# Cached keys read in a channel-first layout, two key buffers and four score banks, in the decode attention of a hybrid decoder step

## The chip, the cores and the metric

One core of a Trainium2 chip. The core has a matrix engine (PE, with its weight loads PEld), a vector engine (DVE), an activation engine (ACT), a general engine (POOL), and SP, which here only issues transfers; 16 DMA engines carry all transfers, whoever issues them. Engines run their own instruction streams and wait for each other on semaphores. The matrix engine reads SBUF and writes PSUM, eight banks of 512 floats per partition.

The metric is device microseconds (us) of one execution. Three runs of the kernel before gave a median of 1763.19 us (1763.14 to 1772.85).

## What is computed

One step of a two-layer decoder over a prompt of 256 tokens and 8 sampled sequences of 8 tokens each. The change lies in the second layer's sparse attention for the sampled sequences. Each of them has 2048 cached positions in 16 pages of 128 tokens, which a page table finds in a pool of 160 pages, and a window of 512 last rows. There are 4 key/value groups of 64 channels and 16 query heads.

```python
'cache_kv':     nrm(2, (n_pool, PAGE_SIZE, N_PAGED, N_KV, HEAD_DIM)),
'state_kv_win': nrm(4, (DEC_BATCH, wbuf, N_KV_ROWS - N_PAGED, N_KV, HEAD_DIM)),
...
past = cache_kv[page_table, :, c].reshape(Bd, past_len, N_KV, HEAD_DIM)   # c = 2: keys, c = 3: values
...
o_c, p_c = ...                                # attention over compressed block tokens
_, idx = lax.top_k(score, 16)                 # importance of 64-row blocks, from p_c
o_s = select_attend(q, qpos, idx, kb, vb, slopes)         # attention over the chosen blocks
o_w = window_dense(q, qpos, sh['kw'], sh['vw'], sh['kpos'], slopes)
o = gates[0] * o_c + gates[1] * o_s + gates[2] * o_w
```

All of it is in fp32. The kernel computes the scores of all 2048 cached positions and adds a large negative number where a block was not chosen.

## The kernel before

The step is a row of stages, most of them matrix products whose weights stream through two slab buffers. The change touches one stage, which follows the products for the queries (`q`) and ends where the output projection (`o`) begins. It has two parts. First the prompt's attention by pairs of heads (`pair_scores`, L893, to `pair_values`, L920), in whose last steps the work for sequence 0 is mixed in (`first_sequence`, L1034 on PE, L2063 on DVE). Then a loop over the 8 sequences, written out in full for every engine.

In the loop the queries of one sequence stand as 128 rows (16 heads by 8 tokens). One turn b does, in PE's order (L1083 to L1111):

- `score_pages(b, 0..3)` and `score_window(b)`, five chunks of 512 cached positions, then `score_new(b+1)` for the next sequence's new and compressed positions. `chunk` (L925) takes the two PSUM banks 2 and 3 in turn and waits before each chunk until DVE has taken the one before last (`s_biased`). A chunk is two fp32 products, which the trace shows as four records at L933.
- `values(b-1)` (L997): the probabilities of the sequence before times its window, compressed and page values, the pages in four groups (`V_loaded`), with `sum_heads(b+1)` (L990) before the last group. After each group `V_used` goes up, and POOL loads the next sequence's group into the same place (L573 to L576): four DMAs of a 128 KB page, in one buffer `vpg`.
- the turns. A score product needs keys with channels on partitions, but a page arrives with tokens on partitions. `turn_keys(b+1, g, q)` (L950) turns four 128x128 tiles into bank q with an identity matrix (L961); DVE copies bank 0 (`keys_out`, L2009, the copy is L2012) and ACT bank 1 (L1413, the copy is L1417) into `KTb`, for pages, or `KTw`, for the window. That is five groups, four of pages and one of the window, by two banks. Between them the probabilities of b are turned (`turn_pages`, `turn_new`, `turn_window`, L969) into banks 5 and 6, which ACT copies out (`probs_out`, L1427), and `importance(b+1)` (L995) and `turn_out(b-1)` (L1032).

DVE's order in turn b (L2098 to L2129): bias and maximum of each chunk (`page_scores`, `window_scores`, the operation is at L1957), softmax weights, the sum of the three branches for b-1 (`branches_out`, L2043 to L2047), the choice of blocks for b+1 (`importance`, `selection`), `heads_out(b-1)` (L2057), and the mask for b+1 in two halves (`kept_blocks`, L2037). `keys_out(b+1, g)` stands between these in five places. ACT does the exponentials, then `probs_out` and its own `keys_out` in turn.

SP issues the keys: for each group of four pages `load_group` (L333) reads four page numbers into registers and issues four DMAs of 128 KB (128 rows of 1 KB) into the only key buffer `kpg`, after the group before was turned (`kt_turned`, L458). After the 16 pages of b it loads the window of b, 1 MB in one DMA (`load_window`, L461), into one of two buffers. The values of the last sequence go into the key buffer (L481).

Of the kernel before, what the change touches and what calls it, by code (L numbers as in the profile page):

```python
# [65 lines left out]
def host_constants():  # L66
# [11 lines left out]
    r, pp = np.divmod(np.arange(WIN), P)  # L78
    dist = qpos - (PAST - WIN + pp * WR + r)[None]
# [83 lines left out]
def program(nc, ins, outs, where):  # L163
    with ExitStack() as ctx:
# [71 lines left out]
        def slab_views(*shape):  # L236
# [43 lines left out]
        kpg, vpg = pages  # L280
        qT = area(GF, 8192, KT, T)
# [9 lines left out]
        wst = [W[:, u, :].rearrange("p (r c) -> p r c", r=WR) for u in range(2)]  # L291

        SPh = area(SF, 3584, 4, 768)
        PTp = area(GF, 8192 + KT * T, 2, 2, 768)
        PC = area(SF, 0, 2, 256)
# [14 lines left out]
            p_weights p_scaled p_turned p_PT p_out o_evac pc_scores pc_centred pc_exp pc_scaled pc_turned pc_out attn_in kt_turned kt_out0 kt_out1  # L310
# [9 lines left out]
        K_loaded = [sem(f"K_loaded{g}") for g in range(NGRP)]  # L320
# [9 lines left out]

        cache = ins["cache_kv"]

# [10 lines left out]
        def sp_program(sp):  # L343
# [110 lines left out]
            def load_keys(b):  # L454

                for g in range(NGRP):
                    if b:
                        sp.wait_ge(m["kt_turned"], 10 * (b - 1) + 2 * g + 2)  # L458
                    load_group(sp, b, g, 2, kpg, K_loaded[g])

            def load_window(b):  # L461
                if b > 1:
                    sp.wait_ge(win_used[b % 2], b // 2)
                sp.dma_start(W[:, b % 2, :], ins["state_kv_win"][b].rearrange("(p r) c g d -> p (r c g d)", r=WR)) \
                  .then_inc(win_loaded[b % 2], 16)
# [10 lines left out]
            load_window(1)  # L476
            load_keys(1)
# [3 lines left out]
            for g in range(NGRP):  # L481
                sp.wait_ge(m["kt_turned"], 10 * (NB - 1) + 2 * g + 2)
                load_group(sp, NB - 1, g, 3, kpg, K_loaded[g])
# [98 lines left out]
        def pe_program(pe):  # L582
# [357 lines left out]
            def score_pages(b, g):  # L940
                for out in (m["kt_out0"], m["kt_out1"]):
                    pe.wait_ge(out, 5 * b + g + 1)
                chunk(NCHUNK * b + 1 + g, [(0, 512, b, lambda q: KTb[:, q, 512 * g:512 * g + 512])])

            def score_window(b):
                for out in (m["kt_out0"], m["kt_out1"]):
                    pe.wait_ge(out, 5 * b + 5)
                chunk(NCHUNK * b + 5, [(0, WIN, b, lambda q: KTw[:, q, :])])

            def turn_keys(b, g, q):  # L950

                if 2 * g + q > 1 or b:
                    pe.wait_ge(m[("kt_out0", "kt_out1")[q]], 5 * b + g)
                if g < NGRP:
                    pe.wait_ge(K_loaded[g], 64 * (b + 1))
                    tiles = [kpg[:, 4 * g + c, q * P:q * P + P] for c in range(4)]
                else:
                    pe.wait_ge(win_loaded[b % 2], 16 * (b // 2 + 1))
                    tiles = [wst[b % 2][:, c, q * P:q * P + P] for c in range(4)]
                for c, t in enumerate(tiles):  # L960
                    mm = pe.transpose(PS[q][:, c * P:c * P + P], t, ident)  # L961
                mm.then_inc(m["kt_turned"], 1)
# [34 lines left out]
            def values(b, between=None):  # L997
# [12 lines left out]
                for c in range(4):  # L1010
                    mm = value(1, 3 + c, P, wst[b % 2][:, c, 256:512], last=c == 3)
# [3 lines left out]
                for g in range(NGRP):  # L1015
# [3 lines left out]
                    elif b < NB - 1:  # L1019
                        pe.wait_ge(V_loaded[g], 64 * b)  # L1020
                    else:
                        pe.wait_ge(K_loaded[g], 64 * (NB + 1))
# [11 lines left out]
            def first_sequence(step):  # L1034
# [7 lines left out]
                for q in range(2):  # L1042
                    turn_keys(0, step, q)
# [33 lines left out]
            for q in range(2):  # L1077
                turn_keys(0, NGRP, q)
# [4 lines left out]
            for b in range(NB):  # L1083
# [25 lines left out]
                if not last:  # L1109
                    for q in range(2):  # L1110
                        turn_keys(b + 1, NGRP, q)  # L1111
# [21 lines left out]
        def act_program(act):  # L1133
# [279 lines left out]
            def keys_out(b, g):  # L1413

                act.wait_ge(m["kt_turned"], 10 * b + 2 * g + 2)
                dst = KTb[:, 1, 512 * g:512 * g + 512] if g < NGRP else KTw[:, 1, :]
                act.activation(dst, PS[1][:, :], ACT.Copy).then_inc(m["kt_out1"], 1)  # L1417

# [37 lines left out]
            for u in range(NH + 3):  # L1456
# [15 lines left out]
                if u >= NH:  # L1472
                    keys_out(0, u - NH)
            act.wait_ge(m["attn_in"], 1)
            heads_out(0)
            keys_out(0, NGRP - 1)
            keys_out(0, NGRP)


            for b in range(NB):  # L1480
                last = b == NB - 1
                exps(b, None if last else lambda: compressed_exp(b + 1))
                if not last:
                    heads_out(b + 1)
                    keys_out(b + 1, 0)
                probs_out(b, 0)
                for g in range(1, NGRP):
                    probs_out(b, g)
                    if not last:
                        keys_out(b + 1, g)  # L1490
                probs_out(b, 4)
                probs_out(b, 5)
                if not last:
                    keys_out(b + 1, NGRP)
# [19 lines left out]
        def dve_program(dve):  # L1514
# [445 lines left out]
            def new_scores(b):  # L1960
# [3 lines left out]
                bank = PS[2 + NCHUNK * b % 2]  # L1964
# [19 lines left out]
            def page_scores(b, g):  # L1984
# [3 lines left out]
                add_max(S[:, at:at + 512], PS[2 + i % 2], selb_kept[:, at:at + 512], peak[:, b % 2, g:g + 1]) \  # L1988
                    .then_inc(m["s_biased"], 1)

            def window_scores(b):
                i = NCHUNK * b + 5
                dve.wait_ge(m["s_scores"], i + 1)
                add_max(S[:, PAST:PAST + WIN], PS[2 + i % 2], cn("win_bias"), peak[:, b % 2, 6:7]) \
# [13 lines left out]

            def keys_out(b, g):  # L2009
                dve.wait_ge(m["kt_turned"], 10 * b + 2 * g + 1)  # L2010
                dst = KTb[:, 0, 512 * g:512 * g + 512] if g < NGRP else KTw[:, 0, :]
                dve.tensor_copy(dst, PS[0][:, :]).then_inc(m["kt_out0"], 1)  # L2012
# [50 lines left out]
            def first_sequence(step):  # L2063

                if step == 0:
                    new_scores(0)
                    keys_out(0, 0)
                    compressed_weights(0)
                if step in (1, 2):
                    keys_out(0, step)  # L2070
                if step == 3:
                    importance(0)
                    keys_out(0, step)
# [22 lines left out]
            keys_out(0, NGRP)  # L2096
            kept_blocks(1)
            for b in range(NB):  # L2098
# [15 lines left out]
                if not last:  # L2114
                    keys_out(b + 1, 0)
                if b:
                    branches_out(b - 1)
                if not last:
                    importance(b + 1)
                    keys_out(b + 1, 1)  # L2120
                    selection(b + 1)
                    keys_out(b + 1, 2)
                if b:
                    heads_out(b - 1)
                if not last:
                    kept_blocks(0)
                    keys_out(b + 1, 3)
                    kept_blocks(1)
                    keys_out(b + 1, NGRP)  # L2129
# [47 lines left out]

# [15 lines left out]
```

## Time and profile before

| | |
|---|---|
| median of three runs | 1763.19 us |
| span of the profiled execution | 1762.3 us |
| PE busy, share of that span | 1678.0 us, 95% |
| DVE / ACT busy | 1137.5 us, 65% / 713.9 us, 41% |
| the loop over sequences, first score chunk to last values | 1309.8 to 1474.9 us |
| one turn of the loop (turns 1 to 6) | 20.93 us |

Times within the trace are counted from the start of the span. "Busy" of PE is modelled: the products are pipelined, and a row of several counts from the first start to the last end. The chain of work that ended last follows the last instruction back to what released each piece, so its pieces add up to the time.

### The profile page before, as it was taken

To read this page: it belongs to the slowest core of one execution; us is meant where nothing else is said; L and a number is where in the kernel's file an instruction comes from. 1 tells how busy PE (TensorE), PEld (TensorE's weight loads), DVE (VectorE), ACT (ScalarE), POOL (GpSimd) and SP (SyncE) were. 2 spreads that over 40 slices of the span, in tenths; PEclk is the share of its full clock that TensorE was granted. 3 is DMA by queue.
4 is the path that set the end of the run, shared out by engine and by line. 5 is a ranking of instruction groups with operands and counts; after the bars stand their busy time and mean duration, and the time that the engine had idled before them with its cause. 6 is when DMAs were issued, how large, how long until landed. Compare 5 with 4: busy or idle time off the path is not lost.

```text
span 1762.3 us, 32831 instructions
## 1 busy us (share of the span) xinstructions
PE 1678.0 (95%) x11514; PEld 1552.9 (88%) x11514; DVE 1137.5 (65%) x2157; ACT 713.9 (41%) x1103; POOL 226.5 (13%) x339
## 2 busy tenths in 40 slices
PE   6999999899999979999998999999989998999998
PEld 5999999788788768999998999999767667999997
DVE  6666556589888677665554566554776665766654
ACT  4333334355555554333333333333555543433322
POOL 0000004054444300000000000000322440000000
PEclk9999999799999979999999999999799999999999
DMA  5556567244434554554579555557216776555543
GB/s 149 151 146 171 160 168 217 72 122 126 134 106 130 208 174 120 144 155 130 148 195 191 152 147 143 139 148 168 97 49 212 252 252 158 134 143 143 144 138 107
DMA packets 376386, 266.16 MB, mean 151 GB/s; under 512 B 30879, under 2 KB 361106, under 8 KB 375008
## 3 DMA queue, kind: packets, MB, share of 16 engines
q1 hardware_dynamic: 351824, 203.40, 41.9%
q0 software_dynamic: 16224, 57.48, 10.4%
q10 hardware_dynamic: 8256, 4.19, 1.6%
q8 instruction: 50, 0.82, 0.2%
q14 instruction: 32, 0.26, 0.0%
HBM read 261.37 MB, written 12.64 MB: 155 GB/s over the span
## 4 chain that ended last, share of the span: by engine, by line
PE 87%; DVE 7%; DMA 2%; ACT 2%; issue 1%; SPq 1%; DVEq 0%; ACTq 0%
PE PSA L590 24%; PE PSA L591 23%; PE PSA L592 23%; PE PSA L691 3%; PE PSA L1001 3%; PE PSA L933 2%; PE PSA L961 1%; DVE S_f32r L1531 1%; PE PSA L893 1%; DMA W<-in_w_kv 1%; PE PSA L786 1%; PE PSA L902 1%; PE PSA L920 1%; ACT S_f32r L1147 1%; DVE S_f L2012 1%
## 5 line engine op out<-in xcount | busy, mean ns | idle before, releaser
L590 PE MATMUL PSA<-H_f32r,S_f32r 128*128 128x320 f32 (+1 forms) x2080 | 688.2, 331 | 23.8 <-DVE H_f32r L1671 23.2
L592 PE MATMUL PSA<-H_f32r,S_f32r 128*128 128x320 f32 (+1 forms) x2080 | 672.3, 323 | 0.0
L591 PE MATMUL PSA<-H_f32r,S_f32r 128*128 128x320 f32 x1824 | 569.6, 312 | 0.0
L1531 DVE TENSOR_TENSOR S_f32r<-W,S_f32r 128x2048 fp32r<-128x2048 f32 (+1 forms) x178 | 365.1, 2051 | 128.6 <-ACT S_f32r L1147 121.2
L590 PEld LDWEIGHTS PSA<-H_f32r,S_f32r 128*128 128x128 f32 x2080 | 397.5, 191 | 35.5 <-issue 23.2
L1147 ACT ACTIVATE S_f32r<-W 128x2048 fp32r<-128x2048 f32 (+1 forms) x178 | 305.3, 1715 | 268.3 <-PE PSA L592 226.9
L592 PEld LDWEIGHTS PSA<-H_f32r,S_f32r 128*128 128x128 f32 x2080 | 397.2, 191 | 12.0
L591 PEld LDWEIGHTS PSA<-H_f32r,S_f32r 128*128 128x128 f32 x1824 | 347.7, 191 | 0.5
L591 PE MATMUL PSA<-G_f32r,S_f32r 128*128 128x320 f32 (+1 forms) x960 | 321.0, 334 | 0.0
L1180 ACT ACTIVATE tmp<-tmp 128x320 f32<-128x320 f32 x96 | 45.3, 472 | 443.1 <-DVE tmp L1608 443.1
L590 PE MATMUL PSA<-G_f32r,S_f32r 128*128 128x320 f32 x704 | 218.3, 310 | 0.9 <-DVE S_f32r L1531 0.9
L592 PE MATMUL PSA<-G_f32r,S_f32r 128*128 128x320 f32 x704 | 217.7, 309 | 0.0
L591 PEld LDWEIGHTS PSA<-G_f32r,S_f32r 128*128 128x128 f32 x960 | 182.4, 190 | 6.0
L1608 DVE TENSOR_TENSOR tmp<-PSA,stat 128x320 f32<-128x320 f32 x96 | 47.2, 492 | 184.0 <-PE PSA L592 183.1
L1778 DVE SCALAR_TENSOR_TENSOR H_f<-G_f,wdw,H_f 128x256 f32<-128x256 f32 x480 | 152.0, 379 | 0.0
L521 POOL DMA_INDIRECT G_f<-in_cache_kv,cslot x128 | 128.3, 1002 | 49.0 <-issue 35.8
L590 PEld LDWEIGHTS PSA<-G_f32r,S_f32r 128*128 128x128 f32 x704 | 132.2, 188 | 1.1 <-issue 1.1
L592 PEld LDWEIGHTS PSA<-G_f32r,S_f32r 128*128 128x128 f32 x704 | 132.1, 188 | 0.0
L1236 ACT ACTIVATE H_f32r<-PSA 128x512 fp32r<-128x512 f32 x128 | 76.7, 599 | 115.7 <-PE PSA L691 115.2
L1768 DVE TENSOR_TENSOR G_f32r<-PSA,H_f32r 128x512 fp32r<-128x512 f32 x128 | 88.3, 690 | 51.2 <-ACT H_f32r L1236 51.2
L691 PEld LDWEIGHTS PSA<-const,W 128*128 128x128 f32 x512 | 66.5, 147 | 22.2 <-issue 3.1
L691 PE MATMUL PSA<-const,W 128*128 128x128 f32 x512 | 80.4, 282 | 4.7 <-ACT W L1230 2.6
(255 smaller groups left out, 1562.9 us busy)
## 6 DMA issues: line engine op xcount, KB each, us to landing
W<-in_w_ff_in SPq DMA_DIRECT2D x176, 512.0 KB, 5.0
W<-in_w_ff_out SPq DMA_DIRECT2D x64, 704.0 KB, 4.7
G_f<-in_cache_kv SPq DMA_DIRECT2D x160, 128.0 KB, 2.7
G_f<-in_cache_kv POOLq DMA_DIRECT2D x96, 128.0 KB, 3.5
W<-in_w_pw SPq DMA_DIRECT2D x16, 512.0 KB, 5.3
W<-in_state_kv_win SPq DMA_DIRECT2D x8, 1024.0 KB, 6.1
out_win_sample<-in_state_kv_win POOLq DMA_DIRECT2D x1, 8064.0 KB, 9.4
W<-in_w_kv SPq DMA_DIRECT2D x6, 1024.0 KB, 5.2
```

Source lines behind the costliest of these rows:

```text
L521: pool.indirect_dma_start(out=STG[u][:, s, :], out_offset=None, in_=pairs, in_offset=bass.IndirectOffsetOnAxis(ap=cslot[:, 8 * u + s:8 * u ...
L590: pe.matmul(out, w[0], x[0], start=start, stop=False)
L591: pe.matmul(out, w[0], x[1], start=False, stop=False)
L592: return pe.matmul(out, w[1], x[0], start=False, stop=stop)
L691: tr = pe.transpose(PS[5 + c][:, g * n:g * n + n], RL[0:n, c, g * P:g * P + P], ident[0:n, 0:n])
L1001: mm = pe.matmul(PS[7][q * HD:q * HD + HD, branch * P:branch * P + P], PT[0:n, c * P + q * HD:c * P + q * HD + HD], v[:, q * P:q * P + P], ...
L1147: act.activation(flat_slab[u][HI][:, 0:ph.cols], flat_slab[u][RAW][:, 0:ph.cols], ACT.Copy) \
L1236: act.activation(self.RT[:, j % 2, c, 0:4 * n], PS[5 + c][:, 0:4 * n], ACT.Copy) \
L1531: dve.tensor_tensor(lo, raw, hi, ALU.subtract).then_inc(m["lo_ready"], 1)
L1608: dve.tensor_tensor(tmp[:, u, :], PS[2 * u + gate][:, 0:T], stat[:, 2, :], ALU.mult) \
L1768: dve.tensor_tensor(RTs[1][:, j % 2, c, 0:4 * P], PS[5 + c][:, 0:4 * P], RTs[0][:, j % 2, c, 0:4 * P], ALU.subtract).then_inc(m["rt_ready" ...
L1778: dve.scalar_tensor_tensor(o, x(b * TAPS_AT_ONCE + (a + 1)), wdw[:, bass.ds(b * (TAPS_AT_ONCE * KT) + (a * KT + KT + k), 1)], o, ALU.mult, ...
```

## The change

The host passes two more tensors, rearranged copies of inputs: `cache_keys`, each page's keys as 128 rows (two groups by 64 channels) of 2 by 128 tokens, and `win_cache`, for each sequence 128 rows with the window's keys in the same manner and its values as before. On the chip:

- The turns of keys on PE and both copies of them (`turn_keys`, `keys_out` on DVE and on ACT) are gone. The score products read the buffers that the DMA filled.
- There are two key buffers `KTS`: the old place, and the first half of the area `S`, in which `KTb` was. Keys of b go into buffer b mod 2 once the scores of b-2 have been made (`s_scores`). The first load into the second buffer waits for the last `q` slab (`slab_used`), which lay there.
- The score chunks take four banks, 0 to 3, and a chunk waits for DVE to have taken the fourth before it.
- Scratch areas of the prompt's attention (`SPh`, `PC`) move. The last sequence's values still go into the first key buffer.

The size of each DMA stays, and POOL's program is the same.

```diff
+        KTS = [area(a, 0, NPAGE, 2, PAGE) for a in (GF, SF)]
-        KTb = area(SF, 0, 2, PAST)
-        KTw = area(SF, 4096 + PAST + WIN, 2, WIN)
-        wst = [W[:, u, :].rearrange("p (r c) -> p r c", r=WR) for u in range(2)]
+        KTw = [W[:, u, 0:2 * WIN].rearrange("p (q t) -> p q t", q=2) for u in range(2)]
+        Vw = [W[:, u, 2 * WIN:].rearrange("p (r c) -> p r c", r=WR) for u in range(2)]
...
+        def score_bank(i):
+            return PS[(2 + i) % 4]
+        def load_keys_group(eng, b, g, loaded):
...
+                eng.dma_start(KTS[b % 2][:, 4 * g + k, :, :].rearrange("p q t -> p (q t)"),
+                              keys_cache[bass.ds(n, 1), :, :].rearrange("a p x -> p (a x)")).then_inc(loaded, 16)
...
             def load_keys(b):
                 for g in range(NGRP):
-                    if b:
-                        sp.wait_ge(m["kt_turned"], 10 * (b - 1) + 2 * g + 2)
-                    load_group(sp, b, g, 2, kpg, K_loaded[g])
+                    if b > 1:
+                        sp.wait_ge(m["s_scores"], NCHUNK * (b - 2) + g + 2)
+                    load_keys_group(sp, b, g, K_loaded[b % 2][g])
...
             load_window(1)
+            sp.wait_ge(m["slab_used"], PH["q"].end + CREDIT)
             load_keys(1)
...
             def chunk(i, mms):
-                if i > 1:
-                    pe.wait_ge(m["s_biased"], i - 1)
-                bank = PS[2 + i % 2]
+                if i > 3:
+                    pe.wait_ge(m["s_biased"], i - 3)
+                bank = score_bank(i)
...
             def score_pages(b, g):
-                for out in (m["kt_out0"], m["kt_out1"]):
-                    pe.wait_ge(out, 5 * b + g + 1)
-                chunk(NCHUNK * b + 1 + g, [(0, 512, b, lambda q: KTb[:, q, 512 * g:512 * g + 512])])
+                pe.wait_ge(K_loaded[b % 2][g], 64 * (b // 2 + 1))
+                chunk(NCHUNK * b + 1 + g, [(0, 512, b, lambda q: KTS[b % 2][:, 4 * g:4 * g + 4, q, :])])
...
                 if not last:
-                    turn_keys(b + 1, 0, 0)
-                    turn_keys(b + 1, 0, 1)
                     importance(b + 1)
-                turn_pages(b, 0)
-                for g in range(1, NGRP):
-                    if not last:
-                        turn_keys(b + 1, g, 0)
+                for g in range(NGRP):
                     turn_pages(b, g)
-                    if not last:
-                        turn_keys(b + 1, g, 1)
                     if b and g == 2:
                         turn_out(b - 1)
                 turn_new(b)
                 turn_window(b)
-                if not last:
-                    for q in range(2):
-                        turn_keys(b + 1, NGRP, q)
```

On PE, one turn of the loop from the last group of page values to the next scores stood like this before (L1001 values, L961 turns of keys, L995 importance, L969 turns of probabilities, L1032 the branches' sum, L933 scores):

```order
L1001 MATMUL PSA<-G_f 64x128 x8
L961 MATMUL PSA<-const,G_f 128x128 x8
L995 MATMUL PSA<-const,tmp 128x33
L969 MATMUL PSA<-const,S_f 128x128 x4
L961 MATMUL PSA<-const,G_f 128x128 x4
...
L1032 MATMUL PSA<-const,tmp 128x128
...
L969 MATMUL PSA<-const,S_f 64x128 x2
L969 MATMUL PSA<-const,S_f 128x128 x5
L961 MATMUL PSA<-const,W 128x128 x8
L933 MATMUL PSA<-S_f,WG_f 64x512 x10
```

And the same place now, where the lines are L998 for values, L992 importance, L966 turns of probabilities, L1029 the branches' sum, L946 scores:

```order
L998 MATMUL PSA<-G_f 64x128 x8
L992 MATMUL PSA<-const,tmp 128x33
L966 MATMUL PSA<-const,S_f 128x128 x12
L1029 MATMUL PSA<-const,tmp 128x128
L966 MATMUL PSA<-const,S_f 128x128 x4
L966 MATMUL PSA<-const,S_f 64x128 x2
L966 MATMUL PSA<-const,S_f 128x128 x5
L946 MATMUL PSA<-G_f,WG_f 64x512 x8
L946 MATMUL PSA<-W,WG_f 64x512 x2
```

The 40 turns of keys are gone from between the values and the scores, and the scores read the page buffer (here G) and the window's buffer W.

On DVE, from the branches' sum of one sequence to the next scores, before (L2012 the key copies, L2037 the mask):

```order
L2047 SCALAR_TENSOR_TENSOR tmp<-PSA,small,tmp 128x128
L2016 COPY imp<-PSA 128x30
...
L2012 COPY S_f<-PSA 128x512
L2025 MAX top<-imp 128x8
...
L2012 COPY S_f<-PSA 128x512
L2057 COPY H_f<-PSA 64x4x8 x4
L2037 TENSOR_TENSOR rows<-H_f,imp 128x1024
L2012 COPY S_f<-PSA 128x512
L2037 TENSOR_TENSOR rows<-H_f,imp 128x1024
L2012 COPY S_f<-PSA 128x512
```

And now (L1976 to L1990 the choice, L2017 `heads_out`, L1997 the mask, L1922 the scores):

```order
L2007 SCALAR_TENSOR_TENSOR tmp<-PSA,small,tmp 128x128
L1976 COPY imp<-PSA 128x30
L1978 MAX top<-imp 128x8
L1980 MATCH_REPLACE imp<-top,imp 128x33
L1985 MAX top<-imp 128x8
L1987 MATCH_REPLACE imp<-top,imp 128x33
L1990 TENSOR_SCALAR imp<-imp 128x33
L2017 COPY H_f<-PSA 64x4x8 x4
L1997 TENSOR_TENSOR rows<-H_f,imp 128x1024 x2
L1922 ISA S_f,peak<-PSA,rows 128x512
```

Four of the five copies stood here (the fifth stood ahead of the branches' sum); what is left keeps its order.

## Rows read from the trace of the kernel before

**Rows 1.** The page: span of the profiled execution.

```profile
span 1762.3 us, 32831 instructions
```

**Rows 2.** Chain over the stage (start us, us, what): six turns, and the first values.

```profile
1320.81 0.87 PE PSA L961 x8
...
1327.46 0.87 PE PSA L961 x8
1328.33 1.03 PE PSA L933 x4
...
1333.84 4.75 PE PSA L1001 x76
...
1453.89 1.03 PE PSA L933 x4
```

**Rows 3.** Chain over one turn: its lines' shares, and pieces in order of time.

```profile
by line: PE PSA L1001 27.5%; PE PSA L933 24.2%; PE PSA L961 13.8%; DVE S_f L2012 9.5%; DVE rows L2037 5.8%; DVE H_f L2057 3.6%; DVE S_f L1957 3.3%; issue 3.0%; PE PSA L969 2.1%; PE PSA L990 2.0%; DVE tmp L2045 1.7%; DVE tmp L2047 1.7%; DVE 
...
1349.26 1.03 PE PSA L933 x4
...
1353.24 1.53 PE PSA L933 x16
1354.77 4.75 PE PSA L1001 x76
...
1360.96 0.60 PE PSA L961 x4
```

**Rows 4.** Groups by line over the same turn: count, busy us, mean ns.

```profile
L961 PE MATMUL PSA<-const,G_f 128*128 128x128 f32 x32 | 4.8, 278 | 0.7 <-DVE S_f L2012 0.7
L1427 ACT ACTIVATE G_f<-PSA 128x512 f32<-128x512 f32 x5 | 3.0, 598 | 1.8 <-PE PSA L969 1.8
```

**Rows 5.** Timeline of PE, same turn: scores of the next sequence, last group of page values.

```profile
1354.12 0.43 PE L933 MATMUL PSA<-kT,WG_f 128*64 128x64 f32 x8
...
1359.86 1.09 PE L1001 MATMUL PSA<-G_f 128*64 128x128 f32 x16
```

**Rows 6.** Timeline of POOL and of SP: issuing values and keys.

```profile
1359.72 2.33 POOL L340 DMA_DIRECT2D G_f<-in_cache_kv  x4 [6.79 <-PE PSA L1001]
...
1370.78 2.33 POOL L340 DMA_DIRECT2D G_f<-in_cache_kv  x4 [1.36 <-issue]
...
1363.51 12.36 SPq L340 DMA_DIRECT2D G_f<-in_cache_kv  x16
1377.13 0.34 SPq L464 DMA_DIRECT2D W<-in_state_kv_win  x1
```

**Rows 7.** DMA, 1376 to 1378 us (queue: packets, MB, share), then 1345 to 1450 (issues).

```profile
q0 software_dynamic: 24, 0.05, 6.9%
...
G_f<-in_cache_kv POOLq DMA_DIRECT2D x81, 128.0 KB, 3.5
G_f<-in_cache_kv SPq DMA_DIRECT2D x80, 128.0 KB, 3.1
```

**Rows 8.** DMA, 1300 to 1345 us, where it is quieter: issues, us to landing.

```profile
G_f<-in_cache_kv SPq DMA_DIRECT2D x36, 128.0 KB, 2.2
```

**Rows 9.** Windows: length, busy us by engine, granted clock, DMA share, GB/s.

```profile
1349.19:1370.12 20.93, 19.51 (x193) 14.08 (x193) 14.29 (x49) 10.36 (x25) 8.64 (x17) 1.00 0.79 257
...
1365.00:1376.00 11.00, 10.25 (x77) 5.87 (x74) 8.88 (x21) 4.57 (x9) 4.97 (x10) 1.00 0.86 277
1379.00:1381.00 2.00, 2.00 (x34) 1.71 (x30) 0.66 (x4) 0.34 (x3) 0.35 (x1) 1.00 1.04 406
```

**Rows 10.** Windows as in rows 9, around PE's idle times.

```profile
1248.00:1251.00 3.00, 0.86 (x4) 0.40 (x3) 2.83 (x10) 0.75 (x4) 1.99 (x4) 0.88 0.15 60
1251.00:1263.50 12.50, 11.20 (x43) 7.39 (x44) 8.06 (x22) 8.30 (x31) 4.87 (x12) 0.50 0.00 0
...
1309.80:1330.00 20.20, 15.11 (x108) 9.54 (x107) 15.77 (x45) 10.96 (x26) 0.00 (x0) 1.00 0.32 96
...
1478.50:1484.60 6.10, 4.51 (x17) 4.54 (x18) 4.76 (x12) 4.79 (x9) 0.00 (x0) 0.54 0.79 172
```

More of the change, by code:

```diff
@@ L319, in program @@
         half_used = [sem("half_used0"), sem("half_used1")]
-        K_loaded = [sem(f"K_loaded{g}") for g in range(NGRP)]
+        K_loaded = [[sem(f"K_loaded{u}{g}") for g in range(NGRP)] for u in range(2)]
         V_loaded = [sem(f"V_loaded{g}") for g in range(NGRP)]
@@ L329, in program @@
         OUTS_DOWN10 = OUTS_KV + FT + KT
+        def score_bank(i):
+            return PS[(2 + i) % 4]
         cache = ins["cache_kv"]
+        keys_cache, win_cache = ins["cache_keys"], ins["win_cache"]
+        def load_keys_group(eng, b, g, loaded):
+            at = b * NPAGE + 4 * g
+            _, ns = nc.values_load_multi_w_load_instructions(ptrow[0:1, at:at + 4], engines=[eng.engine], min_val=0,
+                                                             max_val=NPOOL - 1)
+            for k, n in enumerate(ns):
+                eng.dma_start(KTS[b % 2][:, 4 * g + k, :, :].rearrange("p q t -> p (q t)"),
+                              keys_cache[bass.ds(n, 1), :, :].rearrange("a p x -> p (a x)")).then_inc(loaded, 16)
         def load_group(eng, b, g, c, page, loaded):
@@ L940, in score_pages @@
             def score_pages(b, g):
-                for out in (m["kt_out0"], m["kt_out1"]):
-                    pe.wait_ge(out, 5 * b + g + 1)
-                chunk(NCHUNK * b + 1 + g, [(0, 512, b, lambda q: KTb[:, q, 512 * g:512 * g + 512])])
+                pe.wait_ge(K_loaded[b % 2][g], 64 * (b // 2 + 1))
+                chunk(NCHUNK * b + 1 + g, [(0, 512, b, lambda q: KTS[b % 2][:, 4 * g:4 * g + 4, q, :])])
             def score_window(b):
[L946 to L962, printed above, removed]
+                pe.wait_ge(win_loaded[b % 2], 16 * (b // 2 + 1))
+                chunk(NCHUNK * b + 5, [(0, WIN, b, lambda q: KTw[b % 2][:, q, :])])
             def turn_probs(b, i, tiles):
@@ L1010, in values @@
                 for c in range(4):
-                    mm = value(1, 3 + c, P, wst[b % 2][:, c, 256:512], last=c == 3)
+                    mm = value(1, 3 + c, P, Vw[b % 2][:, c, :], last=c == 3)
                 mm.then_inc(win_used[b % 2], 1)
@@ L1484, in act_program @@
                     heads_out(b + 1)
[L1485 to L1494, printed above, removed]
+                for i in range(6):
+                    probs_out(b, i)
             split(PH["o"], 0, 0)
@@ L2175, with keys_by_channel, window_by_branch @@
          ((NB, WIN, 2, NKV, HD), "win_sample"), ((1, 1, HIST, D), "conv_prompt"), ((1, NB, HIST, D), "conv_sample")]
+def keys_by_channel(rows):
+    a = np.asarray(rows)
+    n, t = a.shape[:2]
+    return a.reshape(n, t, 2, 2, HD).transpose(0, 3, 4, 2, 1).reshape(n, P, 2 * t)
+def window_by_branch(win):
+    a = np.asarray(win)
+    v = a[:, :, 1].reshape(NB, WR, P, NKV * HD).transpose(0, 2, 1, 3).reshape(NB, P, WR * NKV * HD)
+    return np.concatenate([keys_by_channel(a[:, :, 0]), v], axis=2)
 def kernel(**inputs):
@@ L2184 @@
     arrays, ins = {}, {}
-    for name, a in {**inputs, "const": table}.items():
+    for name, a in {**inputs, "const": table, "cache_keys": keys_by_channel(inputs["cache_kv"][:, :, 2]),
+                    "win_cache": window_by_branch(inputs["state_kv_win"])}.items():
         a = np.ascontiguousarray(a)
```

51 lines of the change are left out of this document (11 added, 40 removed).

## The prediction, made before the changed kernel ran

> **What bounds the kernel now.** I read the page first: the profiled span is 1762.3 us [rows 1], and the median of the runs is 0.9 us more, so a saving on the span is taken from 1763.2. Most of that span is weight products, which the change does not touch. What it touches is the loop over the 8 sequences, so the next view is the chain of waits over that stage. Turn 1 begins its scores at 1328.33 and turn 7 at 1453.89 [rows 2]: six turns in 125.56 us, 20.93 each, all alike. Each microsecond off a turn is worth six.
>
> Then the chain inside one turn, from 1349.26 to 1370.19 [rows 3]. Scores and the next sequence's scores take it to 1354.77, values to 1360.96, and the rest, over 9 us, goes to and fro between turns of keys on PE, their copies on DVE, DVE's choice of blocks and its mask. The reader should see in the shares that PE's turns of keys (L961, 13.8%) and DVE's copies of them (L2012, 9.5%) are on that chain: 23.3% of 20.93 is 4.9 us. PE looks 93% busy (19.51 of 20.93, [rows 9]), but part of that is turns which wait in between.
>
> Last I read DMA, since a shorter turn asks for the same bytes in less time. A turn loads 16 pages of keys, 16 of values and a window: 32 x 131,072 bytes and 1 MB more, 5.24 MB. Over the turn the DMA engines are busy 0.79 of the time at 257 GB/s [rows 9]. This is the row that sets my forecast.
>
> **What goes, and the new turn engine by engine.** The 40 turns of keys go, 5 copies of 0.69 us on DVE and 5 of 0.60 on ACT.
>
> *PE.* Taking the chain's 4.9 us out of 20.93 leaves 16.0. Built from below: the window's chunk runs unhindered from 1353.24 to 1354.12 [rows 3, 5], 0.88 a chunk, so with four banks five chunks take 4.4, the next sequence's scores 0.65 (1354.12 to 1354.77), together 5.05 where there were 5.5. Values take 6.19 (1354.77 to 1360.96), unchanged. The turns of probabilities, with two banks as before, go at the pace of ACT's copies of 0.60 [rows 4]: six groups, of which the first two need not wait; with the importance product ahead I count 4.1 us until PE is free. Sum 15.3. The scores now stand in PE's queue before DVE has its mask, and four banks let PE make all four page chunks while DVE is still at it; that is the difference of 15.3 from 16.0.
>
> *DVE.* Busy 14.29 less five copies, 3.45, leaves 10.8 [rows 9]. Its waits on ACT's exponentials and on `turn_out` stay; following its queue I get 14.7, just under PE. ACT has 7.4 of work left.
>
> *Score products from the page buffer.* The moving operand is now four pieces of 128 columns 1 KB apart instead of one of 512. No row shows this. Below, it costs nothing. Above, it costs as much as if each were four products of 128 columns: 16 records of that size take 1.09 us [rows 5] where a chunk takes 0.88, so 0.2 x 5 = 1.0 us a turn. I take nothing, since each product still is one instruction, and since PE is not the last bound in my sum.
>
> *SP.* Sixteen pages of keys take 12.36 us to issue and the window with the wait ahead of it about 1 [rows 6], 13.4 a turn. With two buffers SP does not wait for turns any more; it waits for the window's buffer (`win_used`), behind which the next keys are queued. They start some 6 us earlier in a turn and have more than a turn until they are scored. The new wait for `slab_used` lies in the prompt's attention, long before keys 1 are needed; I cost it at nothing, and the loop's first turn would have to be waiting for keys to show otherwise.
>
> *POOL.* Its groups begin 3.69 us apart (1359.72 to 1370.78 is three), 14.76 us for four [rows 6]. It starts when the first group of values has been used and ends, in the row shown, at 1373.11.
>
> *The values' way round.* This is the stall that comes next. `vpg` is single: values for the next turn are loaded only once used. The packets of POOL's queue end at 1376.3 or so: the two windows from 1376 still show 24 of them [rows 7]. PE took the last group at 1359.86 [rows 5]. So a turn cannot be shorter than 1376.4 - 1359.86 = 16.5 us at this landing time. Where it could be less: a page from SP lands after 3.1 us in the loop and 2.2 in the quiet stretch before it [rows 7, 8]; 0.9 less gives 15.6. That reason is real, because keys will start earlier and be finished when the last values come.
>
> *DMA.* 0.79 x 20.93 = 16.5 us of DMA time a turn [rows 9]. Between ends: in the stretch where keys and values run together 5.24 MB at 277 GB/s take 18.9 us; 8 KB rows of the window run at 406 GB/s at a share of 1.04 [rows 9], and at that rate all would take 12.9. The pages keep their size and 1 KB pieces, so I take 16.5, which the two last items give independently.
>
> The Trainium skill, page DMA: Bandwidth & Descriptors, section Bandwidth, puts the HBM limit of a core at about 358 GB/s; by that 5.24 MB would need 14.6 us (an estimate from the page), less than PE's turn, and the sum would be the first rival's. The rows contradict it on both sides, 277 with small pieces and 406 with long ones, so they decide.
>
> So a turn goes from 20.93 to 16.5: 4.43 x 6 = 26.6 us.
>
> *Before turn 1.* Turn 0 holds six pieces of key turns on the chain, the first at 1320.81 and the last at 1327.46, 4.7 us together [rows 2], and half a microsecond from the banks: 5.2 us. The turns for sequence 0 lie in the prompt's last steps, beside POOL's weighing; I count them at nothing, at most another 4.7. Against this stands the clock. In turn 0 there are no values for PE to do, and it will wait for the compressed weights, by my count of DVE's and ACT's queues some 5 us. Before, PE was busy 15.1 of 20.2 there and kept a clock of 1.00; but where it was busy only 0.86 of 3 us the granted clock then stood at 0.50, the lower level (1.2 GHz), for 12.5 us, and after another idle stretch at 0.54 for 6.1 [rows 10]. Half speed for 6.1 us costs 3.0; I put in 0.4 of it, 1.2. Net 4.0, with bounds 2 and 10.
>
> *After the loop* nothing changes: turn 7 has no key turns, and its values come from SP's queue, now sooner.
>
> Sum: 26.6 + 4.0 = 30.6 us off, **1732.6 us**.
>
> **The rivals.**
>
> *DMA keeps up* (0.27). If values land 0.9 sooner and packets take no more than they must, PE's 15.3 is the turn: 5.63 x 6 + 4.0 = 37.8, 1725 us. For it: with earlier keys, the last values are alone on the engines. Against: a share of 0.79 over 20.93 is over one at 15.3.
>
> *DMA falls behind* (0.20). If 277 GB/s is all that mixed pages get, a turn is 18.9: 2.03 x 6 + 4.0 = 16.2, 1747 us. Then scores wait for keys or values for POOL's pages. For it: the mixed stretch shows 0.86 and still no more. Against: in that stretch both queues were held by what SP and POOL issue, 0.5 MB in 3.69 and in 3.1 us, which is about that rate.
>
> *PE's clock falls every turn* (0.05), and this one ends slower. The mechanism is PE waiting for the last group of values, in each turn, long enough for the lower level. With 12.5 us of it a turn, as at 1251, half is lost: 16.5 + 6.2 = 22.7, 1.8 x 6 - 4.0 = 6.6 more, 1770 us; with PE's whole 15.3 at half speed a turn is 30.6 and the time 1817. It decides from 21.6 us a turn, that is 10 us at the lower level in each. Against: PE would still be busy over nine tenths of the turn, and the loop now shows 1.00 [rows 9]. The Trainium skill, page TensorE: Matmul & The Clock Gate, section HAM oscillation, describes just such a loop, in which a wait for DMA in every step lets the clock fall each time; no row of this loop shows it yet.
>
> **How the numbers follow.** My case has 0.48 and its time is the forecast. The range must leave out no more than 0.2: it runs from below the first rival (no clock loss, 1724, and some of the bound before turn 1) to the second, 1722 to 1748; what lies outside is the clock and part of the ends, about 0.12. About 1% can be told from no change here, 17.6 us, so faster means below 1745.6: my case, the first rival and nearly half of the second, 0.84. Within 1%: the rest of the second and the mild end of the third, 0.14. Slower by over 1% needs the third at its worst, 0.02.
>
> **What would show it.** In the new profile: no turns of keys or their copies in the loop; score chunks 0.88 apart; turns of 16.5 us; PE waiting once a turn, before the last group of page values, with POOL almost never waiting; a DMA share near one; the first values at about 1330 instead of 1333.84; a dip of the granted clock, if any, only in turn 0. I am wrong if PE waits nowhere (first rival), if the scores wait for keys (second), or if the granted clock is below 1.00 in turns 2 to 6 (third).

## The result, and the profile after

The changed kernel takes 1751.91 us (median of 8 runs, 1747.7 to 1755.61) against 1763.36 for the kernel before in the same comparison (8 runs, 1760.5 to 1773.01). The ratio is 0.992, with an interval of 0.9897 to 0.9943: 11.4 us off, where 30 were forecast and the range ended at 15.

Page of the changed kernel, its head and two rows of its DMA issues (count, KB each, median us to landing):

```profile
span 1753.2 us, 32030 instructions
...
PE 1658.0 (95%) x11194; PEld 1531.0 (87%) x11194; DVE 1111.9 (63%) x2117; ACT 694.6 (40%) x1063; POOL 227.9 (13%) x339
...
G_f<-in_cache_kv POOLq DMA_DIRECT2D x96, 128.0 KB, 4.0
W<-in_win_cache SPq DMA_DIRECT2D x8, 1024.0 KB, 8.3
```

PE lost 20 us of busy time and 801 instructions are gone [rows 1], yet the span lost only 9.1. The chain over the loop tells where the rest is (start us, us, what; L946 the score chunks, L998 the values):

```profile
1331.64 4.89 PE PSA L946 x32
1336.54 3.02 PE PSA L998 x44
1339.65 0.54 POOLq L349
...
1355.12 7.68 DMA G_f<-in_cache_kv
1362.85 1.97 PE PSA L998 x16
...
1369.90 4.89 PE PSA L946 x32
1374.79 3.02 PE PSA L998 x44
...
1392.88 8.15 DMA G_f<-in_cache_kv
1401.08 1.98 PE PSA L998 x16
...
1408.13 4.89 PE PSA L946 x32
...
1430.81 7.46 DMA G_f<-in_cache_kv
...
1449.81 5.62 PE PSA L998 x92
```

The reader should see two things. The chain starts alike every 38.2 us, so the pattern has a period of two turns, where before every turn took 20.93 [rows 2]. And in every second turn it runs over DMA: the last page of values takes 7.5 to 8.2 us to land. PE's own rows give the turns between, and the wait in brackets:

```profile
1346.77 3.65 PE L946 MATMUL PSA<-G_f,WG_f 128*64 128x512 f32 x16
1355.94 1.09 PE L998 MATMUL PSA<-G_f 128*64 128x128 f32 x16 [0.34 <-DMA G_f<-in_cache_kv]
1356.97 0.49 PE L987 MATMUL PSA<-const,S_f 128*128 128x128 f32 x2
1362.85 1.97 PE L998 MATMUL PSA<-G_f 128*64 128x128 f32 x16 [5.39 <-DMA G_f<-in_cache_kv]
1369.83 3.65 PE L946 MATMUL PSA<-S_f,WG_f 128*64 128x512 f32 x16
...
1379.88 1.09 PE L998 MATMUL PSA<-G_f 128*64 128x128 f32 x16
...
1385.01 3.65 PE L946 MATMUL PSA<-G_f,WG_f 128*64 128x512 f32 x16
```

From 1346.77 to 1369.83 are 23.06 us, from 1369.83 to 1385.01 are 15.18. All in order, from score chunks to score chunks: turn 0 takes 17.25, the next six 15.19, 23.06, 15.18, 23.05, 15.19, 22.05. The waits in the long ones are 5.39, 5.93 and 4.94. The group after a wait runs 1.97 where it runs 1.09 otherwise, and the granted clock says why. Windows of the changed kernel (length, busy us by engine, granted clock, DMA share, GB/s):

```profile
1356.00:1361.70 5.70, 1.46 (x18) 1.09 (x18) 0.28 (x2) 0.28 (x1) 3.07 (x6) 0.93 1.00 365
1361.70:1367.50 5.80, 4.65 (x28) 4.03 (x29) 2.23 (x11) 0.92 (x2) 3.36 (x7) 0.50 1.05 345
...
1336.50:1374.80 38.30, 31.77 (x308) 21.59 (x308) 22.00 (x85) 15.71 (x41) 17.28 (x32) 0.91 0.83 276
```

PE has 1.46 us of work in 5.7 us, and for the 5.8 that follow it is granted 0.50, the lower level of 1.2 GHz. A long turn is 7.87 us longer than a short one: 5.4 of wait, the rest the slow products behind it.

**Where the 9.1 us of the two profiles come from.** The prompt's attention begins 2.5 us earlier; what runs before it was not changed, and over the runs below its start lies anywhere from 1232.7 to 1239.8. From its start to the first values of the loop 103.3 us pass, where it was 98.1: 5.2 lost. From the first values to those of the seventh turn: 1336.54 to 1449.81, 113.27, where it was 1333.84 to 1458.94, 125.10: 11.8 won. Behind that 21.15 in both. 2.5 - 5.2 + 11.8 = 9.1.

### The profile page after: what moved, and what is told of

Its sections match the earlier page's. It is cut to its first block, busy times and chain, and to the rows that moved or that the text cites. A ratio compares the mean times of both kernels' runs of the same rounds, so it can differ in the third digit from the quotient of the medians.

```text
span 1753.2 us, 32030 instructions
## 1 busy us (share of the span) xinstructions
PE 1658.0 (95%) x11194; PEld 1531.0 (87%) x11194; DVE 1111.9 (63%) x2117; ACT 694.6 (40%) x1063; POOL 227.9 (13%) x339
## 4 chain that ended last, share of the span: by engine, by line
PE 85%; DVE 5%; DMA 4%; issue 2%; ACT 2%; POOLq 1%; SPq 1%; POOL 0%; DVEq 0%; ACTq 0%
PE PSA L603 24%; PE PSA L604 23%; PE PSA L605 23%; PE PSA L704 3%; PE PSA L998 2%; PE PSA L906 1%; DMA G_f<-in_cache_kv 1%; DVE S_f32r L1496 1%; PE PSA L946 1%; PE PSA L966 1%; PE PSA L915 1%; PE PSA L933 1%; DMA W<-in_w_kv 1%; DMA W<-in_w_ff_in 1%; ACT S_f32r L1130 1%
## 5 line engine op out<-in xcount | busy, mean ns | idle before, releaser
L603 PE MATMUL PSA<-H_f32r,S_f32r 128*128 128x320 f32 (+1 forms) x2080 | 687.2, 330 | 23.9 <-DVE H_f32r L1636 23.2
## 6 DMA issues: line engine op xcount, KB each, us to landing
out_win_sample<-in_state_kv_win POOLq DMA_DIRECT2D x1, 8064.0 KB, 11.4
```

Source lines behind the costliest of these rows:

```text
L603: pe.matmul(out, w[0], x[0], start=start, stop=False)
```

## The experiments

In the expectations, the theory that blames the window's megabyte is W; K blames the next keys, and B the sum of all bytes. Clocks are the granted ones; "low" is the time at 0.50 from 1226 us to the first values of the loop, added up from windows of 1 us.

**Who holds up the last values?** In the long turns of the changed kernel the window's burst and the next keys are issued just when POOL issues the last group of values. The timeline of SP's queue:

```profile
1353.46 0.43 SPq L477 DMA_DIRECT2D W<-in_win_cache  x1
1355.44 13.41 SPq L343 DMA_DIRECT2D G_f<-in_cache_keys  x16
```

POOL's rows, the last group for one turn, the first for the next, and the start of the one after:

```profile
1353.33 2.33 POOL L353 DMA_DIRECT2D G_f<-in_cache_kv  x4 [1.38 <-issue]
1357.02 2.33 POOL L353 DMA_DIRECT2D G_f<-in_cache_kv  x4 [1.36 <-issue]
...
1379.75 1.14 POOL L353 DMA_DIRECT2D G_f<-in_cache_kv  x2 [9.35 <-PE PSA L998]
```

Before, the last group was issued at 1370.78 and the window at 1377.13 [rows 6], when the values had landed. So first the window, then the keys were made small: from sequence 2 on `e1` leaves out 15/16 of the window's columns and `e2` 7/8 of each key page's.

`e1_small_window`:

```diff
-                sp.dma_start(W[:, b % 2, :], win_cache[b]).then_inc(win_loaded[b % 2], 16)
+                n = 2 * D if b < 2 else 128
+                sp.dma_start(W[:, b % 2, 0:n], win_cache[b][:, 0:n]).then_inc(win_loaded[b % 2], 16)
```

> From sequence 2 on only 128 of the window's 2048 columns are loaded (64 KB instead of 1 MB), so those outputs are not the reference's. In the changed kernel turns alternate between 15.2 and 23.0 us (19.1 on average), and in the long ones PE waits 5.4 to 5.9 us for the last group of values, whose pages were issued at the same moment as the window. Theory W (the window's burst in front of the last values is what makes them late): the wait falls below 1 us in all turns, turns 15.2 to 16, about 1728 to 1733 us. Theory K (the stream of keys makes them late): the wait shrinks by less than half, turns 17.5 to 19 on average, 1742 to 1752. Theory B (too many bytes in all): 4.3 of 5.2 MB a turn are left, 15.2 us at the 277 GB/s that the changed kernel moves on average, so no wait either. Any of them can be off by some 10 us by how long the clock stays at its lower level in the prompt's attention (34 us in the changed kernel's profile, 12.5 in that of before).

Span 1738.7 us, time 1740.62. PE's timeline:

```profile
1352.61 1.09 PE L999 MATMUL PSA<-G_f 128*64 128x128 f32 x16 [1.91 <-DMA G_f<-in_cache_kv]
```

The waits fall from 5.4 to 1.91, 1.75, 0.26 and 0.92 within the six turns (one of 4.66 comes behind them, at 1437.5), and the group after the first of them keeps its 1.09. After turn 0 the turns are 15.19, 17.32, 15.18, 18.80, 15.19 and 16.67.

`e2_small_keys`:

```diff
-                eng.dma_start(KTS[b % 2][:, 4 * g + k, :, :].rearrange("p q t -> p (q t)"),
-                              keys_cache[bass.ds(n, 1), :, :].rearrange("a p x -> p (a x)")).then_inc(loaded, 16)
+                w = 256 if b < 2 else 32
+                eng.dma_start(KTS[b % 2][:, 4 * g + k, :, :].rearrange("p q t -> p (q t)")[:, 0:w],
+                              keys_cache[bass.ds(n, 1), :, :].rearrange("a p x -> p (a x)")[:, 0:w]).then_inc(loaded, 16)
```

> From sequence 2 on each key page brings only 32 of its 256 columns (16 KB instead of 128 KB, as many DMAs), so those outputs are not the reference's. Theory W (window's burst): the window still meets the last group of values; a wait of 2 us or more stays in every second turn, turns 16.5 to 18 on average, 1737 to 1745 us. Theory K (keys): the wait is gone, turns 15.2 to 15.5, about 1728 us. Theory B (bytes in all): 3.4 MB a turn, 12.3 us at 277 GB/s, no wait, turns 15.2.

Span 1737.7, time 1739.57. PE's timeline:

```profile
1350.84 1.09 PE L999 MATMUL PSA<-G_f 128*64 128x128 f32 x16 [3.30 <-DMA G_f<-in_cache_kv]
...
1387.09 1.97 PE L999 MATMUL PSA<-G_f 128*64 128x128 f32 x16 [4.60 <-DMA G_f<-in_cache_kv]
```

With seven eighths of the keys' bytes gone, the wait still is 3.3 to 4.6 in every second turn, and the turns are 15.19, 19.76, 15.19, 22.24, 15.19 and 20.01. So within the six turns the window is the larger part (16.4 us a turn in the mean without it) and the keys the smaller (17.9 without them, 18.95 with both), but neither takes the wait to zero alone: W is half right, and K has the rest. B is out, since it expected no wait in either run.

`e3_window_late` moves the burst behind three of the next keys' four groups:

```diff
...
-            for b in range(2, NB):
-                load_keys(b)
+            load_keys(2)
+            for b in range(2, NB - 1):
+                load_keys(b + 1, range(3))
                 load_window(b)
+                load_keys(b + 1, range(3, NGRP))
+            load_window(NB - 1)
```

> All bytes are loaded; SP issues the window of b after three of the four key groups of b+1 instead of ahead of them. Theory W (the window at that place makes the values late): the last values then meet keys only; they land in 4 us instead of 5.6 to 8, waits of 1 to 2 us, turns 16 to 17, 1732 to 1738 us, unless the window itself comes late for its scores. Theories K and B (keys, or all bytes): the same bytes stand ahead in sum, turns stay near 19 and the time within 4 us of 1752.

Span 1743.8, time 1745.72. PE's timeline:

```profile
1346.09 1.08 PE L949 MATMUL PSA<-W,WG_f 128*64 128x512 f32 x4 [1.82 <-DMA W<-in_win_cache]
...
1353.61 1.09 PE L1001 MATMUL PSA<-G_f 128*64 128x128 f32 x16 [0.83 <-DMA G_f<-in_cache_kv]
```

Neither side's time came: PE now waits 1.46 to 1.82 for the window, and later 2.59 and, behind the six turns, 6.73 for values after all. The times of these three runs mix in the prompt's attention, where the low time was 41.0, 27.3 and 40.9 us. From the first scores of turn 1 to the end of the span, which leaves that out, it is 413.5 us in e1, 415.5 in e2 and 418.4 in e3, where the changed kernel took 421.6 and, in a second profile (e8 below), 419.4. Turning the order of the transfers only moves the wait. What stands out in all three is that short turns are always 15.19, so PE's own turn is known. What is left is the place the values land in.

**Is it the single value buffer?** `e4_six_value_groups` keeps every byte and every product, but gives the values six places of four pages where there were four, so POOL may issue two groups ahead:

```diff
+        Vslot = [vpg[:, 4 * g:4 * g + 4, :] for g in range(NGRP)] + [area(SF, 6656, 4, 256), area(GF, 13696, 4, 256)]
...
-            for b in range(1, NB - 1):
-                for g in range(NGRP):
-                    pool.wait_ge(m["V_used"], NGRP * (b - 1) + g + 1)
-                    load_group(pool, b, g, 3, vpg, V_loaded[g])
+            pool.wait_ge(m["p_out"], NH // 2)
+            for j in range(NGRP, NGRP * (NB - 1)):
+                if j > 5:
+                    pool.wait_ge(m["V_used"], j - 5)
+                load_group(pool, j // NGRP, j % NGRP, 3, Vslot[j % 6], V_loaded[j % 6])
...
```

> The values get a ring of six groups of pages instead of one buffer of four, in places that are free in the loop, so POOL issues two groups ahead of their use. Same bytes, same result. If the single value buffer is what turns a late landing into a wait (my sum's way round of 16.5 us, with a landing of 7 to 8 instead of 3.5 us): no wait of PE for values, turns 15.2 to 15.8, which is PE's own work, the clock at 1.00 throughout turns 2 to 6, 1728 to 1733 us. If DMA as such is the bound (10.5 MB in two turns of 38.2 us, 274 GB/s), turns stay at 18 to 19, 1745 to 1752 us, with PE waiting for values or keys elsewhere.

The median is 1727.07 us (1721.71 to 1733.48) against 1767.21 in the same comparison, ratio 0.977 (0.9718 to 0.9823); span 1721.6. Windows of three turns:

```profile
1337.98:1353.17 15.19, 14.61 (x154) 9.82 (x153) 11.01 (x43) 7.77 (x21) 8.93 (x17) 1.00 0.93 303
1353.17:1368.35 15.18, 14.61 (x153) 9.81 (x152) 10.98 (x43) 7.76 (x21) 8.59 (x17) 1.00 1.06 358
1368.35:1383.54 15.19, 14.62 (x154) 9.82 (x153) 10.98 (x43) 7.78 (x21) 8.32 (x17) 1.00 1.04 350
```

Every turn is PE's 15.19, no wait for DMA is left in the loop, and the granted clock is 1.00. The same 5.24 MB a turn that took 20.93 us before fit into 15.19 at up to 358 GB/s, and from the first scores of turn 1 to the end it is 398.8 us. The pages do not land sooner for it (DMA issues, 1345 to 1430 us):

```profile
G_f<-in_cache_kv POOLq DMA_DIRECT2D x63, 128.0 KB, 4.8
```

In the changed kernel the median in the same stretch was 4.0. So the landing is no shorter; PE just does not need the page so soon. So the cause is the single buffer with the longer landing, and DMA's rate is not the bound.

**What the banks and the second key buffer are worth** is now plain, since nothing else waits. `e5_six_two_banks` is e4 with two score banks:

```diff
-            return PS[(2 + i) % 4]
+            return PS[2 + i % 2]
...
-                if i > 3:
-                    pe.wait_ge(m["s_biased"], i - 3)
+                if i > 1:
+                    pe.wait_ge(m["s_biased"], i - 1)
```

> The six value groups of the run before, with the score chunks back on two banks (2 and 3). If my account of the banks is right (five chunks at 0.88 instead of about 1.0 each, and PE making its scores ahead while DVE still has the mask to do), the turn grows from 15.19 by more than the 0.46 us of the chunks: PE can make only two page chunks ahead, so DVE's mask and its 0.75 us a chunk come onto the path. By my count of DVE's queue DVE starts on the scores 6.4 us after the last values and PE must then alternate with it: 16.0 to 17.0 us a turn, 1733 to 1740 us. If the banks do not matter, 15.2 to 15.6 and about 1727.

Span 1740.1, time 1741.96. PE's timeline:

```profile
1349.86 1.94 PE L949 MATMUL PSA<-G_f,WG_f 128*64 128x512 f32 x8
1352.46 1.94 PE L949 MATMUL PSA<-G_f,WG_f 128*64 128x512 f32 x8 [0.67 <-DVE peak L1926]
...
1366.17 1.94 PE L949 MATMUL PSA<-S_f,WG_f 128*64 128x512 f32 x8
```

A turn is 1366.17 - 1349.86 = 16.31, and the wait on DVE between pairs of chunks is back: the banks are worth 1.12 us a turn, once the values are out of the way. That is 6.8 us over the six turns. The span is 18.5 longer than e4's, and the rest lies ahead of the first values: the prompt's attention began 4.2 later and took 7.7 more, with 44.4 us low where e4 had 27.3.

`e6_six_one_key_buffer` is e4 with one key buffer:

```diff
-        KTS = [area(a, 0, NPAGE, 2, PAGE) for a in (GF, SF)]
+        KTS = [area(a, 0, NPAGE, 2, PAGE) for a in (GF, GF)]
...
-                    if b > 1:
-                        sp.wait_ge(m["s_scores"], NCHUNK * (b - 2) + g + 2)
+                    if b:
+                        sp.wait_ge(m["s_scores"], NCHUNK * (b - 1) + g + 2)
...
```

> The six value groups, with both key buffers in one place: keys of b wait for the scores of b-1. Issuing 16 pages takes SP 12.4 us, and between the last page scores of one turn and the first of the next there are about 11 us, so if the second buffer is needed, scores wait 2 to 5 us for keys in each turn: 17 to 20 us a turn, 1738 to 1756 us. If it is not, turns stay at 15.2.

Span 1757.4, time 1759.51. From the first scores of turn 1 to the end it is 425.4 us, so all that e4 won there is gone again; the rest of the time is a prompt's attention of 103.3 us, with 51.2 low. PE's timeline:

```profile
1392.63 1.97 PE L949 MATMUL PSA<-G_f,WG_f 128*64 128x512 f32 x4 [4.29 <-DMA G_f<-in_cache_keys]
1396.06 1.98 PE L949 MATMUL PSA<-W,WG_f 128*64 128x512 f32 x4 [1.46 <-DMA W<-in_win_cache]
```

The same pattern comes back with keys in the part of the values: turns of 15.2 and 21.7 to 23.6 in alternation, and products at half speed behind the wait. So a single buffer gives it for keys as it does for values; other operands were not tried.

**The clock ahead of the loop.** The 5.2 us lost before the first values are the other miss. In this stretch the clock falls in every profile while these products of 16 columns run (timeline of PE, changed kernel), and it is low for a time that differs:

```profile
1235.58 4.21 PE L1051 MATMUL PSA<-kcTp,G_f 64*128 64x16 f32 x58
```

`e7_six_fill` is e4 with six extra products of no use, where PE otherwise waits for DVE in the prompt's attention:

```diff
                 if u == 4:
+                    pe.wait_ge(m["pc_centred"], 1)
+                    for _ in range(6):
+                        pe.matmul(PS[7][:, :], ident, xT[:, 0:2, 0:256], start=True, stop=True)
                     pe.wait_ge(m["pc_scaled"], 1)
```

> The six value groups, with six extra products (128x128 by 512 columns, into a bank that is overwritten later) while PE waits for the compressed probabilities in the prompt's attention, 2 to 3 us of idle time. In all profiles so far the granted clock falls to 0.50 at about 1238 us of the span and rises for good between 1262 and 1285. Theory C (PE's idle time keeps the clock down): it rises by about 1255, and the 3 to 12 us that the stage lost come back, 1715 to 1722 us, with less spread than 1721.7 to 1733.5. Theory D (it is decided by the narrow products of the stage itself): the lower level lasts as before, and the extra products cost up to 2 us: 1722 to 1735.

`e8_changed_again` is the changed kernel itself, profiled once more.

> The changed kernel once more, for a second profile. If the length of the lower clock in the prompt's attention is a matter of the run and not of the change, it differs from the 34 us of the first profile by several us, and the time goes with it (half of the difference); the loop's turns alternate between 15.2 and 22 to 23 us as before. If it belongs to the change, it is 34 us again.

Windows over the same three stretches, first of the changed kernel:

```profile
1238.00:1246.00 8.00, 8.00 (x49) 6.71 (x47) 6.62 (x19) 4.09 (x16) 2.32 (x5) 0.57 0.95 380
1246.00:1251.00 5.00, 1.92 (x8) 1.01 (x7) 4.72 (x15) 1.76 (x7) 1.30 (x4) 0.72 0.96 315
...
1262.00:1285.00 23.00, 23.00 (x85) 15.27 (x86) 11.21 (x30) 11.36 (x40) 6.50 (x16) 0.50 0.00 1
```

The same program again, e8:

```profile
1238.00:1246.00 8.00, 7.80 (x45) 6.22 (x43) 6.52 (x19) 3.69 (x13) 2.78 (x7) 0.62 1.00 403
1246.00:1251.00 5.00, 2.04 (x8) 1.48 (x9) 4.72 (x15) 2.22 (x9) 1.14 (x3) 0.65 0.96 298
...
1262.00:1285.00 23.00, 23.00 (x159) 16.71 (x158) 19.47 (x53) 18.29 (x70) 10.56 (x27) 1.00 0.00 1
```

With the extra products, e7:

```profile
1238.00:1246.00 8.00, 8.00 (x60) 7.00 (x59) 6.39 (x17) 3.94 (x16) 1.64 (x4) 0.57 0.99 376
1246.00:1251.00 5.00, 5.00 (x17) 2.59 (x16) 4.76 (x14) 1.62 (x7) 1.99 (x4) 1.00 1.05 352
...
1262.00:1285.00 23.00, 23.00 (x164) 16.33 (x164) 19.22 (x52) 18.14 (x71) 11.25 (x29) 1.00 0.01 2
```

All three are at the lower level for most of the first 8 us, 0.57 to 0.62 in the mean. In the next 5 us the two runs of the changed kernel get the full clock back for a short time and lose it again, with PE busy only 1.92 or 2.04. Then one run of the same program stays at 0.50 until 1285, the other has its full clock back at 1261. With the extra products PE is busy all 5 us and the clock stands at 1.00 from there to turn 0 of the loop. That is what theory C expected, and D is out for this second fall; the first one comes in e7 too. The whole stretch, with the low time:

| profile | low, us | start of the prompt's attention to first values, us |
|---|---|---|
| before | 20.5 | 98.1 |
| changed | 51.2 | 103.3 |
| changed again (e8) | 27.3 | 92.2 |
| six value groups (e4) | 27.3 | 92.2 |
| with fill (e7) | 13.6 | 88.4 |

From e8 to the changed kernel's first profile are 23.9 us more at the low level and 11.1 more in time; half of 23.9 is 12.0. So the 5.2 lost are the clock of that run. In the other runs without fill, e1 to e6, the low time lies between 27.3 and 51.2 as well, well above the 13.6 of e7. e8 ran 1741.25 (span 1739.3), 13.9 of span below the other profile. Its turns alternate as before: 15.19, 23.10, 15.20, 23.04, 15.19 and 20.25. With the same 92.2 us ahead of the first values, e8 and e4 can be compared directly: from there to the values of the seventh turn 111.5 and 90.7, so the two more places are worth 20.9 us. The median of e7 is 1720.89 us (1719.02 to 1723.35) against 1770.26, ratio 0.9726 (0.9691 to 0.9761). It is the fastest version, but its interval overlaps that of e4, so what the fill itself gains is shown in the clock and the stretch above (and in the mean clock of the runs, 0.968 to 0.974 in four, where e4's four had 0.960 to 0.967), and not settled in the time.

## Why the prediction was wrong, step by step

Of span, 30.6 us were forecast and 9.1 came. Of the 21.5 between, 14.8 lie in the six turns (26.6 forecast, 11.8 measured) and 9.2 before them (4.0 won forecast, 5.2 lost measured), less the 2.5 ahead of the prompt's attention.

**The step that failed is the values' way round.** The prediction saw the right stall, in the right place: one buffer, the last group of page values, PE waiting for it. It took the landing time as it was before, 3.5 us in the median [rows 7], and reasoned that it could only get shorter, because keys would be finished by then. The runs show 7.5 to 8.2 for the page that PE waits for. Freed from the turns of keys, SP waits for the window's buffer alone, and PE frees that just ahead of the page values. So the megabyte and the next keys go out while POOL issues the last group; e1 and e2 show what each adds. The prediction followed SP's queue for whether keys would be late, which they never are, and not for what it would run beside.

**Its arithmetic of the stall was also wrong.** It took a bound on one turn for the length of each. In the first long turn POOL was released at 1339.65 by the first group's use and the last page landed at 1362.85: a way round of 23.2. PE reached the place where it needed the page at 1357.46, 17.8 us after the release, and waited for the rest. But PE waits behind three groups that it has already used, so POOL issues the next turn's groups during the wait (at 1357.02, in the fence above, it goes straight on). Its last packets for that turn have landed by 1374, and PE takes that group at 1379.88, some 6 us later and without a wait. POOL then issues nothing for 9.35 us, so the turn after starts again from PE's release, without a lead. So a wait comes in every second turn only, 5.39, 5.93 and 4.94, which is 2.7 a turn in the mean. That the waits alternate is shown by the turns; that the lead is the reason is worked out from these rows and was not tested by itself.

**DMA's need was mis-sized.** 16.5 us a turn came from a busy share of 0.79 [rows 9], as if a share of one were the limit and every byte cost what it cost there. In e4 the share reads 1.06 and the rate is 358 GB/s, 39% more than before, with a share only 34% higher. The pages have the same size and the same 1 KB pieces there, so the 277 GB/s of [rows 9] was not what small pieces allow. The prediction set aside the Trainium skill's limit for a core's HBM, about 358 GB/s (page DMA: Bandwidth & Descriptors, section Bandwidth), because rows lay on both sides of it. The lower side falls with e4: 350 and 358 in its turns agree with the page, and its 14.6 us a turn, an estimate from the page, lies below the 15.19 measured. The upper side stands: 380 and 403 GB/s over 8 us, in the windows of the prompt's attention above, are more than the page's figure.

**PE's turn was right**: 15.3 forecast, 15.19 measured. Score chunks and the next sequence's scores take 4.89 (5.05 forecast), so the moving operand in four pieces costs nothing that shows. SP and POOL were right too: keys are never waited for, and POOL's groups still stand 3.69 apart (1353.33 to 1357.02). So was "after the loop 0": 21.15 in both. POOL's own wait was not as forecast: 9.35 us in every second turn, where it was to wait almost never.

**Before turn 1** the forecast was 4.0 won, with bounds of 2 and 10; the profile shows 5.2 lost, e8 5.9 won. The turns of keys did go, and turn 0 did get its dip: PE waits 4.23 us there and the clock falls, as it was given a weight of 0.4. What was missing is that the low stretch in the prompt's attention, 12.5 us at 0.50 in [rows 10], is not of fixed length. The profile of before had been read as if it were. At the same clock the change did more here than forecast: e8 won 5.9 with 6.8 us more at the low level than before, half of which is 3.4, so about 9 us by this estimate, where 5.2 were put in.

**The rivals.** DMA keeping up at 15.3 a turn (0.27) is what e4 does, and what the change would do with room for values. DMA falling behind (0.20) came nearest in numbers: 18.9 a turn, and the mean measured is 113.27 / 6 = 18.9. That is luck: its reason is refuted by e4, which moves the same bytes in 15.19. The clock falling in the wait (0.05) is real, and its sign came (0.91 over two turns, where 1.00 was before), but it is small: in every second turn, with 5.8 us at 0.50 and some 2.5 us lost, where it would have decided from 10 us in each. The Trainium skill's account of it (page TensorE: Matmul & The Clock Gate, section HAM oscillation), a wait for DMA in each step of a loop that lets the clock fall, agrees with the windows above for the turns that wait.

**What stays open**: why the low stretch in the prompt's attention ends at 1261 in one run and at 1285 in another of the same program, and whether the change makes the long case more frequent; of the kernel before there is one profile only. The runs timed of the changed kernel have mean clocks of 0.955 to 0.962, near its slower profile; e8 had 0.965.

## What to carry to other kernels

When a change frees a transfer queue from a wait, look for what that queue will now issue at the same moment as the transfers that the path waits for: their landing time is no constant (2.2, 3.5 and 7.7 us for the same 128 KB here). A buffer with one place turned the longer landing into a wait here, and two more places of four pages took the six turns from 111.5 to 90.7 us without a shorter landing. A busy share of the DMA engines is not a capacity: 0.79 did not say what the transfers could reach.

## What was not expected of the hardware

- The DMA share goes above one (1.06), and the rate grows faster than the share: 257 GB/s at 0.79 [rows 9], 358 at 1.06.
- The time at the lower clock in one stage was 27.3 and 51.2 us in two runs of the same program; six extra products in an idle stretch brought it to 13.6.
- A stall of 5.4 us costs 7.87, because the products behind it run at 0.50 for 5.8 us.
